# Adaptive-norm weight slices in twos, and spread over the up projections, in a two-layer decoder step

### What does this kernel compute?

```python
def ada_terms(c, w, b):                       # c: (1 or 8, 1024), w: (1024, 6144)
    return jnp.split(jax.nn.silu(c) @ w + b, 6, axis=-1)

for layer in range(2):
    sh1, sc1, g1, sh2, sc2, g2 = ada_terms(c, w_ada[layer], b_ada[layer])
    h = modulate(rms_norm(x, norm_g[layer, 0]), sh1, sc1)
    ...                                       # layer 0: attention and conv; layer 1: gated MLP
    x = x + g1[:, None, :] * mix
    h = modulate(rms_norm(x, norm_g[layer, 1]), sh2, sc2)
    x = x + g2[:, None, :] * (jnp.square(jax.nn.relu(h @ w_ff1[layer])) @ w_ff2[layer])
return rms_norm(x, g_final), ...
```

### What does the change do?

In group 3 the slices, which stood ahead of units 1 to 7 (the last two together), stand in twos ahead of units 1, 3, 5 and 7. In groups 4 and 5 four slices, in twos, stand ahead of units 0 and 4 of the down projection of block 1 (block 2), and the other four, in twos, inside the up projection of the next block, ahead of its parts 0 and 2. The copies and turns of groups 4 and 5 move later accordingly: the copy of group 4 to ScalarE's step 0 of the down projection of block 2, behind the preparation of that step's weights, its turn on TensorE ahead of unit 1; the copy of group 5 to the first step of the last down projection, its turn behind that projection's unit 0. No arithmetic changes.

```diff
--- before.py
+++ after.py
@@ -857,6 +857,8 @@
                     t = T + m
                     if nn == 1 and m == 6:
                         ada_copy(2)
+                    if nn == 2 and m == 0:
+                        ada_copy(5)
                     step_none(t // 4, t % 4)
                     if m >= 1:
                         act.wait_ge(psum_free, 2 + t)
@@ -1119,8 +1121,8 @@
                             forms_odd_hi(layer, ODD_FORMS[s])
                         if b == 0 and s in EVEN_FORMS:
                             forms_even_hi(layer, EVEN_FORMS[s])
-                        if s == 7 and ada and b:
-                            ada_copy(3 + b)
+                        if s == 0 and ada and b == 2:
+                            ada_copy(4)
 
                 down(0)
                 for b in FAST:
@@ -1297,6 +1299,8 @@
                         if nn == 1 and m == 7:
                             turn_parts(2, (24, 40))
                             shift_lo()
+                        if nn == 2 and m == 2:
+                            ada_turn(5)
                         if nn == 2 and m == 4:
                             dve.wait_ge(w_pe, 1)
                             for half in range(2):
@@ -1726,8 +1730,6 @@
                     form_lo(n, "t4")
                     if j:
                         hid_lo(n - 1)
-                    elif layer == 0 and b > 1:
-                        ada_turn(2 + b)
                     if j < 3:
                         form_lo(n + 1, "b1")
                         form_lo(n + 1, "t12")
@@ -1822,6 +1824,8 @@
                             if s == 5:
                                 weight_sums(n, first=False)
                         step_resid(t // 4, t % 4, R0 + 8 * b + s, s, gate, last=True, between=between)
+                        if ada and b == 2 and s == 2:
+                            ada_turn(4)
 
                 down(0)
                 for b in FAST:
@@ -2375,6 +2379,9 @@
                 B = fast_ix(layer, b)
                 for j in range(4):
                     n, t = 4 * B + j, PAIR_T[4 * B + j]
+                    if layer == 0 and b > 1 and j % 2 == 0:
+                        ada_chunk(2 + b, 4 + j)
+                        ada_chunk(2 + b, 5 + j)
                     for k, bank in enumerate((SB0, SB5, SB1[j % 2], SB0, SB1[j % 2], SB5, SB1[j % 2])):
                         if k == 0:
                             pe.wait_ge(lo_form, LO_FORM0 + early_form(n, "b1"))
@@ -2414,9 +2421,12 @@
                 def down(b):
                     if layer == 0 and b:
                         for s in range(8):
-                            ada_chunk(3 + b, s)
+                            if s % 4 == 0:
+                                ada_chunk(3 + b, s // 2)
+                                ada_chunk(3 + b, s // 2 + 1)
+                            if s == 1 and b == 2:
+                                ada_turn(4)
                             unit(q0 + 4 * b + 2 + s // 4, s % 4, of(hid), hid_k(b) if s == 0 else None)
-                        ada_turn(3 + b)
                         return
                     with pe.Fori(0, 2) as i:
                         for s in range(4):
@@ -2424,10 +2434,9 @@
 
                 early_unit(T0, nn)
                 for s in range(1, 8):
-                    if layer == 0:
+                    if layer == 0 and s % 2:
                         ada_chunk(3, s - 1)
-                        if s == 7:
-                            ada_chunk(3, 7)
+                        ada_chunk(3, s)
                     unit(q0 + s // 4, s % 4, of(hn), rows=NROW + 1)
                 if layer == 0:
                     ada_turn(3)
@@ -2440,6 +2449,8 @@
                 if layer == 0:
                     for s in range(8):
                         unit(q0 + 14 + s // 4, s % 4, of(hid), hid_k(3) if s == 0 else None)
+                        if s == 0:
+                            ada_turn(5)
                         if s == 2:
                             pe.wait_ge(ws_in, 16)
                             pe.wait_ge(ada_T, 6)
```

### Where does the old version spend its time?

How to read it: one execution, slowest core, us unless ns; L and a number is a source line. 1 busy time by engine, 2 the same in 40 slices (tenths; PEclk the granted TensorE clock), 3 DMA queues, 4 the chain that set the end, 5 groups by cost and what they waited for, 6 DMA issues and landing times.

```text
span 1329.0 us, 25734 instructions
## 1 busy us (share of the span) xinstructions
PE 1297.9 (98%) x10334; PEld 1210.3 (91%) x10334; DVE 763.4 (57%) x1411; ACT 560.9 (42%) x976; POOL 187.8 (14%) x270
## 2 busy tenths in 40 slices
PE   8999999999999999999999999999989999999997
PEld 6789877778888999899899999999989999999997
DVE  3534331666655875465456744667568764745765
ACT  3533331555344455145146322224444561642764
POOL 4300063971411000000000300003000000000000
PEclk9999999999999999999999999999999999999998
DMA  9977787215564425635525322223213231231342
GB/s 335 381 264 246 233 287 257 96 64 184 199 222 159 159 64 189 197 122 189 192 64 173 98 64 68 65 96 96 64 64 111 64 128 64 96 128 48 111 163 96
DMA packets 128835, 196.00 MB, mean 147 GB/s; under 512 B 5884, under 2 KB 104713, under 8 KB 125652
## 3 DMA queue, kind: packets, MB, share of 16 engines
q1 hardware_dynamic: 112004, 122.83, 28.4%
q0 software_dynamic: 16720, 71.64, 15.0%
HBM read 189.82 MB, written 4.62 MB: 146 GB/s over the span
## 4 chain that ended last, share of the span: by engine, by line
PE 89%; DVE 4%; ACT 3%; issue 2%; DMA 2%; POOL 0%; DVEq 0%; SPq 0%; ACTq 0%; POOLq 0%
PE gemm L1940 53%; PE gemm L2404 19%; PE gemm L2369 4%; PE aux_ps L1975 2%; PE gemm L2096 2%; PE aux_ps L2144 1%; PE stat_ps L2108 1%; DMA raw_panels<-in_w_in_ab 1%; ACT w_hi L683 1%; PE stat_ps L2044 1%; PE stat_ps L2286 1%; ACT P L1007 1%; PE aux_ps L2025 1%; DMA ada_w<-in_w_ada 1%; DVE w_lo L1189 1%
## 5 line engine op out<-in xcount | busy, mean ns | idle before, releaser
L1940 PE MATMUL gemm<-hid_split,w_hi 128*128 128x272 f32 x2048 | 344.4, 290 | 4.6 <-DVE hid_split L1326 4.0
L1940 PE MATMUL gemm<-h_split,w_hi 128*128 128x272 f32 (+1 forms) x1792 | 312.2, 296 | 3.2 <-DVE w_lo L1189 1.8
L1940 PEld LDWEIGHTS gemm<-hid_split,w_hi 128*128 128x128 f32 x2048 | 291.3, 190 | 18.5 <-issue 11.7
L1940 PEld LDWEIGHTS gemm<-h_split,w_hi 128*128 128x128 f32 x1792 | 254.5, 189 | 29.0 <-issue 22.7
L1189 DVE TENSOR_TENSOR w_lo<-raw_panels,w_hi 128x1024 fp32r<-128x1024 f32 x144 | 175.2, 1221 | 118.4 <-ACT w_hi L683 118.2
L683 ACT ACTIVATE w_hi<-raw_panels 128x1024 fp32r<-128x1024 f32 x144 | 150.4, 1053 | 190.6 <-PE gemm L1940 182.2
L1940 PE MATMUL gemm<-hid_split,w_lo 128*128 128x272 f32 x1024 | 212.8, 290 | 0.0
L1940 PE MATMUL gemm<-h_split,w_lo 128*128 128x272 f32 (+1 forms) x896 | 186.3, 289 | 0.0
L1940 PEld LDWEIGHTS gemm<-hid_split,w_lo 128*128 128x128 f32 x1024 | 161.4, 189 | 0.0
L2404 PE MATMUL gemm<-act_t,w_hi 128*128 128x272 f32 x768 | 146.3, 287 | 0.0
L1940 PEld LDWEIGHTS gemm<-h_split,w_lo 128*128 128x128 f32 x896 | 141.7, 188 | 0.0
(11 more groups left out here) (353 smaller groups left out, 1819.1 us busy)
## 6 DMA issues: line engine op xcount, KB each, us to landing
raw_panels<-in_w_ff SPq DMA_DIRECT2D x68, 1024.0 KB, 5.3
ada_w<-in_w_ada POOLq DMA_DIRECT2D x36, 1024.0 KB, 5.8
kv_ring<-in_cache_k SPq DMA_DIRECT2D x64, 256.0 KB, 3.4
raw_panels<-in_w_in_ab SPq DMA_DIRECT2D x12, 1024.0 KB, 10.8
kv_ring<-in_cache_v POOLq DMA_DIRECT2D x36, 256.0 KB, 4.3
raw_panels<-in_w_in_c SPq DMA_DIRECT2D x8, 1024.0 KB, 5.4
v_third<-in_cache_v POOLq DMA_DIRECT2D x28, 256.0 KB, 4.7
ada_first<-in_w_ada POOLq DMA_DIRECT2D x8, 512.0 KB, 11.7
```

The costliest lines, as they stand in the source:

```text
L1940: ins = mm(G[slot][:, 512 - T0W * (1 - half):512 + (T0W + rows) * half], w[:, s, k, :], rhs(k, part, T0W * half, T0W + rows * half), start ...
```

### How long did it take before?

| what | before |
|---|---|
| time, median of 3 runs | 1329.02 us (1328.91 to 1330.88) |
| profiled execution, its own time | 1331.19 us |
| span of its trace | 1329.0 us |
| TensorE busy | 1297.9 us (98%) |
| VectorE, ScalarE, GpSimd busy | 763.4, 560.9, 187.8 us |
| share of TensorE in the chain that ended last | 89% |
| mean granted TensorE clock | 0.994 |
| slices of groups 2 to 5: TensorE records, first to last | 256, 321.2 to 669.1 us |
| waits of TensorE between 365 and 690 us | none listed |

### What was expected?

The prediction took TensorE to bound the kernel, with no wait listed between 365 and 690 us. Its terms summed as 1329.0 - 3.7 + 5.2 + 3.0 = 1333.5 us; it predicted 1333.3 us, range 1330.0 to 1335.2.

### What happened to the run time?

New time over old: 1.0029, so close to no change.

| what | before | after |
|---|---|---|
| median, 14 runs each, side by side | 1330.89 us | 1334.71 us |
| ratio after / before | | 1.0029, 95% interval 1.002 to 1.0039 |
| profiled execution, its own time | 1331.19 us | 1336.05 us |
| span of its trace | 1329.0 us | 1334.3 us |
| TensorE busy | 1297.9 us (98%) | 1294.2 us (97%) |

The kernel became slower by 0.29%, some 3.9 us. TensorE is busy for 3.7 us less than before over the whole span, and yet the end comes later.

The account below looks back on a forecast made before the run.

Parts of the forecast that it names:

- The wait: Down projection of block 2, TensorE before slice 0 of group 5: stands still for group 4's copy until about 623.3, some 5.2 us.
- The saving: Groups 3 to 5: eleven pairs made out of lone slices, each 0.34 us less than two lone slices, about 3.7 us off.
- The spread: Slices of groups 4 and 5 placed over up projections: saves nothing more, since TensorE does not wait in either place.
- the order on ScalarE: Block 2's down projection: group 4's copy follows squares and weight halves; if it does not hold slice 0 up, 1325.3 us.
- The clock's part: Behind the wait in block 2's down projection: about 5.9 us at half clock, as in layer 1, 3.0 us lost.

### Why was the prediction right?

**The main cause.** The change makes eleven pairs of slices and saves 3.7 us by them, but it puts one copy, that of group 4, on ScalarE behind the preparation of the next down projection's weights, and TensorE's first slice of group 5 has to wait for that copy. The wait is 5.13 us long, and TensorE runs at half clock for some microseconds after it, which costs another 2.41 us: 5.13 + 2.41 - 3.7 is about +3.8 us. The stretch of the kernel that the change touches grew by 3.86 us and the median by 3.82, a ratio of 1.0029 (1.002 to 1.0039). With that one copy moved forward into a gap of ScalarE's in the up projection and all else of the change kept, the stretch is 3.69 us shorter than in the kernel before and the whole kernel faster (ratio 0.9976, 0.9958 to 0.9994). With that copy and the turn that follows it moved back in the kernel before, and nothing else, the stretch grows by 7.36 us (ratio 1.0044, 1.0023 to 1.0065).

**The saving was foreseen at 3.7 us.** The price of a lone slice was taken from the trace before as its 1.00 us plus 0.19 us by which the unit behind it gets longer, and that of a pair from the one pair that existed, 1.85 us. Eleven times the difference of 0.34 is 3.7. The kernel before with the slices in twos, nothing spread, has a stretch that is 3.69 us shorter. Its whole time (ratio 0.9981, 0.9962 to 1.0001) fits this without excluding zero.

**The spread was foreseen to be worth nothing.** TensorE has no wait in either place. With the slices spread and the copy early, and with the slices in twos but not spread, the stretch takes 372.57 us both times, so the slices inside the up projections neither gain nor lose. That they were the cost is out.

**The wait was foreseen at 5.2 us and is 5.13.** It was read from ScalarE's timeline before the change: the two weight halves that stand ahead of the new place end at 622.64, the copy takes 0.60 more, and the slice had begun at 618.12. These terms give 5.12, which the prediction rounded up. In the changed kernel the copy ends some 5 us after the up projection, as this list of work says. The step that could have failed is the order on ScalarE; it held.

**The clock's part was mis-sized, 3.0 us foreseen and 2.41 measured.** The prediction took it from a wait of 4.01 us in layer 1, after which work from 995.49 to about 1001.4, some 5.9 us, had run at half clock. The stretch in which that wait ended, in the kernel before (window, its us, TensorE busy and instructions, clock, DMA share, GB/s):

```profile
994.00:996.00 2.00, 0.51 (x2) 0.65 0.00 0
```

This mean of 0.65, and one of 0.64 in the stretch from 1000 to 1002, put the clock at 0.50 from about 994.6 to 1001.4 (an estimate, with 1.00 as the only other value), so only some 0.9 us of the half clock fell into the wait. In the changed kernel the means are 0.67 in the stretch from 620 and 0.63 in that from 626, which gives about 620.7 to 627.5 by the same estimate; work began again at 622.52, so some 1.8 us fell into the wait and about 5.0 us of work ran slow. The prediction carried the 5.9 us over from the shorter wait unchanged. The kernel before with only that copy and its turn moved back lost about 2.27 us in the same way (slice and unit 9.49 us instead of 7.22). That the idle time is what brings the clock down was tried: with 44 transposes to fill the wait the clock stayed at 1.00, the pair took 1.92 us where it had taken 3.64, and the stretch became 2.33 us shorter, though the slice still had to wait for the copy. The whole time of that kernel (ratio 1.0019, 1.0002 to 1.0036) is no proof by itself. The Trainium skill's page "TensorE: Matmul & The Clock Gate" (section "What's actually happening") says that the clock has two levels, 1.2 and 2.4 GHz; the trace agrees, with 0.50 and 1.00 in all stretches shown here but those in which it changes.

**The time itself.** 1333.3 us was predicted and 1334.71 measured. The prediction counted from a trace span of 1329.0 us, while the runs of the kernel before that were made beside the changed one have a median of 1330.89, 1.9 us more. Its change of +4.3 us (its terms add up to 4.5, and it gives no reason for the 0.2 less) stands against +3.8 by the medians and +3.86 by the stretch, some 0.5 too much. The two errors have opposite signs, and that they partly cancel, to 1.4 us, is luck; the wait, the saving and the drop of the clock are not.

### What carries over to other kernels?

When work is moved or merged on the bounding engine, list the single-buffer handshakes that move with it, and read from the other engine's timeline what now stands ahead of each: here one copy of 0.6 us behind two weight halves cost twice what eleven merged pairs saved. A short piece that releases the bounding engine belongs ahead of long preparation, or into a gap that the other engine has already; ScalarE had 1.10 us idle in the last step of the up projection. A wait on TensorE is to be priced with the slow work behind it, here 2.41 us on top of 5.13.

### What did the runs show of the hardware that was not expected?

The same code ahead of the changed stretch ended at 360.97 to 366.10 us in the six profiles, a spread of 5.1 us and more than the whole effect. In the two in which it ended last, at 365.11 and 366.10, TensorE had one wait of 3.3 us for VectorE near 290 us (transposes that wait for the tile `P`) that the other four do not show; what let the other four differ by up to 2.0 us was not traced to one wait. Loads of adaptive-norm weights stand in that part of the chain in all six, but between 200 and 362 us they held TensorE up for 0.3 to 1.1 us in all. The stretch by itself repeated to 0.01 us between two different kernels, one profile each, so for changes of some tenths of a per cent it is the better measure, beside many runs.

The longer wait was not the one with the more slow work behind it. By the estimate from the granted clocks, some 5.9 us of work ran at half clock behind the wait of 4.01 us in layer 1, about 5.0 us behind the wait of 5.13 us in the changed kernel, and about 4.8 us behind the 5.12 us that the late copy alone cost (clock 0.77 in the window at 628 us, work from 624.08 on). The last two lost 2.41 and 2.27 us; each figure is from one profile.
